# One weight array and one 3 MB transfer per expert in a two-block transformer kernel on Trainium2

### Which function is being tuned?

```python
def expert_block(args):
    xe, e = args
    return (jax.nn.silu(xe @ w_gate_l[e]) * (xe @ w_up_l[e])) @ w_down_l[e]

yb = lax.map(expert_block, (xb, block_e)).reshape(n_slots, d)
routed = jax.ops.segment_sum(yb * slot_w[:, None].astype(yb.dtype), slot_tok, num_segments=t + 1)[:t]
shared = (jax.nn.silu(xt @ w_sh_gate_l) * (xt @ w_sh_up_l)) @ w_sh_down_l
return (routed + shared).reshape(b, l, d)
```

### Which lines change?

The host lays out each expert's gate, up and down as one array `w_gd` of 6144 float32 per partition (24 KB) instead of the two arrays `w_gu` (4096) and `w_dn` (2048). On chip, a place is one tile of 6144, of which `GUB` and `DNB` are views at the same addresses as before. `load` has one wait and one transfer, and all of PE's waits for weights name the one semaphore that is left for each place. The overflow loop does the same.

```diff
-    for _ in range(3):
-        GUB.append(ar(4096).rearrange("p (k n) -> p k n", k=8))
-        DNB.append(ar(2048).rearrange("p (k n) -> p k n", k=2))
+    places = [ar(6144) for _ in range(3)]
+    GUB = [w[:, 0:4096].rearrange("p (k n) -> p k n", k=8) for w in places]
+    DNB = [w[:, 4096:6144].rearrange("p (k n) -> p k n", k=2) for w in places]
...
-    came_gu, came_dn = [S.dma(f"gu{i}") for i in range(3)], [S.dma(f"dn{i}") for i in range(3)]
+    came_w = [S.dma(f"gu{i}") for i in range(3)]
...
         if n >= 3:
-            freed(e, n, "gu")
-        e.dma_start(GUB[r], I["w_gu"][bass.ds(ex, 1)][0] if w else I["w_gus"]).then_inc(*came_gu[r].up(w))
-        if n >= 3:
             freed(e, n, "dn")
-        e.dma_start(DNB[r], I["w_dn"][bass.ds(ex, 1)][0] if w else I["w_dns"]).then_inc(*came_dn[r].up(w))
+        e.dma_start(places[r], I["w_gd"][bass.ds(ex, 1)][0] if w else I["w_gds"]).then_inc(*came_w[r].up(w))
...
-                e.wait_ge(*came_gu[place_of(w)].at(w))
+                e.wait_ge(*came_w[place_of(w)].at(w))
...
-                e.wait_ge(*came_dn[place_of(w)].at(w))
+                e.wait_ge(*came_w[place_of(w)].at(w))
...
-            e.dma_start(GUB[place_of(None)], I["w_gu"][bass.ds(ex, 1)][0]).then_inc(o["w"], 16)
-            e.dma_start(DNB[place_of(None)], I["w_dn"][bass.ds(ex, 1)][0]).then_inc(o["w"], 16)
+            e.dma_start(places[place_of(None)], I["w_gd"][bass.ds(ex, 1)][0]).then_inc(o["w"], 16)
...
-            e.wait_ge(o["w"], i * 32 + 32)
+            e.wait_ge(o["w"], i * 16 + 16)
```

More of the change, by code:

```diff
@@ L1854, in experts @@
     ar(4096)
-    GUB, DNB = [], []
-    for _ in range(3):
-        GUB.append(ar(4096).rearrange("p (k n) -> p k n", k=8))
-        DNB.append(ar(2048).rearrange("p (k n) -> p k n", k=2))
+    places = [ar(6144) for _ in range(3)]
+    GUB = [w[:, 0:4096].rearrange("p (k n) -> p k n", k=8) for w in places]
+    DNB = [w[:, 4096:6144].rearrange("p (k n) -> p k n", k=2) for w in places]
     K.after_ring = ar.at
@@ L1970, in pe @@
         x.then_inc(*mm.up("route"))
-        e.wait_ge(*came_gu[2].at(0))
+        e.wait_ge(*came_w[2].at(0))
         shared_gu(e, 0)
@@ L2063, in shared_y @@
         if n == 0:
-            e.wait_ge(*came_dn[2].at(0))
+            e.wait_ge(*came_w[2].at(0))
         else:
@@ L2361, in ov_sp @@
     def ov_sp(e, k):
-        freed(e, k, "gu")
         freed(e, k, "dn")
@@ L3540, in gu @@
         return np.stack([g, u], 4).reshape(-1, 8, 128, 512).transpose(0, 2, 1, 3)
-    A["w_gus"] = gu(f("w_sh_gate"), f("w_sh_up"))[0]
-    A["w_gu"] = gu(f("w_gate")[0], f("w_up")[0])
     dn = lambda m: m.reshape(-1, 2, 128, 1024).transpose(0, 2, 1, 3)
-    A["w_dns"] = dn(f("w_sh_down"))[0]
-    A["w_dn"] = dn(f("w_down")[0])
+    both = lambda a, b: np.concatenate([a.reshape(-1, 128, 4096), b.reshape(-1, 128, 2048)], 2)
+    A["w_gds"] = both(gu(f("w_sh_gate"), f("w_sh_up")), dn(f("w_sh_down")))[0]
+    A["w_gd"] = both(gu(f("w_gate")[0], f("w_up")[0]), dn(f("w_down")[0]))
     A["ctx_2"] = f("ctx_2")[0]
```

### What did one profiled run look like?

The page is one execution under the profiler, slowest core; times in us unless marked ns, Lnnn a source line. Parts: engine busy times, 40 slices in busy tenths (PEclk is TensorE's granted clock), DMA queues, the critical chain, the costliest instruction groups (busy, mean ns, idle before and its releaser), DMA issues.

```text
span 2944.7 us, 37367 instructions
## 1 busy us (share of the span) xinstructions
PE 2654.1 (90%) x15685; PEld 1314.7 (45%) x15685; DVE 863.6 (29%) x1541; ACT 445.3 (15%) x987; POOL 479.3 (16%) x386
## 2 busy tenths in 40 slices
PE   7998899999999899999999799978988888888896
PEld 4545667744445454444454344643322223323232
DVE  2045456521144411111111268641211111111212
ACT  2013233211022111111111211610000000000001
POOL 0002433402001243443334101010000000000000
PEclk9999899999999999999999899988999999999999
DMA  5110356322224699999999622448999999999996
GB/s 238 57 57 0 126 188 194 127 114 108 86 82 157 231 386 386 370 353 346 364 376 370 232 103 79 155 181 348 425 427 426 425 427 426 425 428 425 425 427 290
DMA packets 107006, 794.47 MB, mean 270 GB/s; under 512 B 20098, under 2 KB 20482, under 8 KB 55384
## 3 DMA queue, kind: packets, MB, share of 16 engines
q1 hardware_dynamic: 81352, 744.03, 62.3%
q0 software_dynamic: 23648, 39.65, 5.5%
q10 hardware_dynamic: 1840, 8.40, 0.7%
HBM read 769.63 MB, written 39.91 MB: 275 GB/s over the span
## 4 chain that ended last, share of the span: by engine, by line
PE 58%; DMA 28%; DVE 9%; issue 2%; ACT 1%; SPq 0%; POOL 0%; POOLq 0%; ACTq 0%; DVEq 0%
DMA arena<-in_w_down 15%; DMA yd<-arena 8%; PE b L3279 8%; PE b L2024 5%; PE b L1583 5%; PE b L579 4%; DMA arena<-h2d,arena 3%; PE b L3294 3%; DVE arena L2763 3%; PE b L2038 3%; PE b L581 3%; PE b L3319 3%; PE b L1650 2%; PE b L1601 2%; PE b L722 1%
## 5 line engine op out<-in xcount | busy, mean ns | idle before, releaser
L3279 PE MATMUL b<-arena 128*64 128x512 f32 x2048 | 451.7, 598 | 27.1 <-DMA arena<-in_w_up 13.8
L2024 PE MATMUL b<-arena 128*64 128x256 f32 x3072 | 355.6, 384 | 5.3 <-DMA arena<-in_w_gu 4.0
L3279 PEld LDWEIGHTS b<-arena 128*64 128x64 f32 x2048 | 155.2, 137 | 317.3 <-issue 273.0
L3294 PE MATMUL b<-arena 128*64 128x512 f32 x1024 | 233.5, 600 | 60.7 <-DMA arena<-in_w_down 45.1
L2024 PEld LDWEIGHTS b<-arena 128*64 128x64 f32 x3072 | 213.0, 137 | 116.9 <-issue 4.6
L2340 POOL DMA_INDIRECT yd<-arena x96 | 152.2, 1586 | 336.2 <-ACT arena L2122 134.8
L2038 PE MATMUL b<-arena 128*64 128x512 f32 x768 | 186.0, 605 | 0.7 <-issue 0.7
L2297 DVE TENSOR_TENSOR arena<-arena,b 128x128 f32<-128x128 f32 x96 | 27.8, 290 | 518.4 <-ACT arena L2115 470.2
L3294 PEld LDWEIGHTS b<-arena 128*64 128x64 f32 x1024 | 72.6, 137 | 220.3 <-issue 117.0
L3417 DVE TENSOR_TENSOR arena<-arena,b 128x512 f32<-128x512 f32 x32 | 20.6, 685 | 476.1 <-PE b L3279 476.1
L1583 PE MATMUL b<-arena 128*128 128x512 f32 x370 | 159.4, 592 | 0.8 <-DVE arena L1405 0.8
(11 more groups left out here) (500 smaller groups left out, 3100.7 us busy)
## 6 DMA issues: line engine op xcount, KB each, us to landing
arena<-in_w_gu SPq DMA_DIRECT2D x65, 2048.0 KB, 8.3
arena<-in_w_down SPq DMA_DIRECT2D x54, 2048.0 KB, 34.6
arena<-in_w_gate SPq DMA_DIRECT2D x48, 2048.0 KB, 38.6
arena<-in_w_up SPq DMA_DIRECT2D x47, 2048.0 KB, 38.7
arena<-in_w_dn SPq DMA_DIRECT2D x65, 1024.0 KB, 11.0
arena<-in_w_mod SPq DMA_DIRECT2D x80, 512.0 KB, 4.2
arena<-in_w_in SPq DMA_DIRECT2D x18, 2048.0 KB, 8.6
arena<-in_w_up SPq DMA_DIRECT2D x34, 1024.0 KB, 37.0
```

The costliest lines, as they stand in the source:

```text
L2024: x = e.matmul(ps[i % 2][64 * j:64 * j + 64, 0:256], XGT[i % 2][:, k % 4, (k // 4) * 64:(k // 4) * 64 + 64], GUB[place_of(w)][:, k, j * 25 ...
L3279: x = e.matmul(ps[b + c][64 * hf:64 * hf + 64, :], XS[:, kb, (n % 2) * 64:(n % 2) * 64 + 64], w[kb % 2][:, u * 512:u * 512 + 512], start=( ...
L3294: x = e.matmul(p[64 * hf:64 * hf + 64, :], H[:, c * 4 + j, hi * 64:hi * 64 + 64], w[i // 2][:, (i % 2) * 1024 + hf * 512:(i % 2) * 1024 + ...
```

### How fast was the old version?

| | us |
|---|---|
| median of 3 runs | 2948.34 |
| lowest and highest of them | 2946.80, 2956.97 |
| profiled execution | 2946.47 |
| its span, first to last instruction | 2944.7 |
| PE busy | 2654.1 (90%) |
| PEld, DVE, ACT, POOL busy | 1314.7, 863.6, 445.3, 479.3 |
| mean granted TensorE clock | 0.975 of full |

### What did the forecast say?

The prediction took PE and the DMA engines, shared by weights and tokens, as both full. It added 8.0 + 1.6 + 0.9 = 10.5 us to the profiled 2946.47 us, forecasting 2957 us, range 2942 to 2995.

### What happened to the run time?

Run time stayed within half a per cent, up by 0.5%.

| | before | with the change |
|---|---|---|
| median, us (8 runs each) | 2954.93 | 2967.88 |
| profiled execution, us | 2946.47 | 2961.84 |
| its span, us | 2944.7 | 2960.2 |
| ratio | 1 | 1.005, 95% interval 1.0039 to 1.0061 |

The kernel is slower by 0.5%, about 15 us; one run of the changed kernel, of 5474.88 us, was disturbed and has no part in the ratio (it does stand in the median, which is 2967.67 without it). The profiled spans differ by 15.5 us too, and all of it lies between the first and the last block of the stage: from the start of block 0's gate/up matmuls to that of block 95's PE took 638.0 us before and takes 653.5 now.

What follows compares the result with a forecast made beforehand.

Steps and rivals of the forecast that it cites:

- SP: On SP, one issue of about 0.33 us and one wait fewer for each of 65 loads, put at zero.
- How late: In a pair of expert loads, the second lands 21.4 us after the first's issue, wanted at 18.96: 2.4 us late.
- is paid once: In the pairs, the 2.4 us lateness does not recur; afterwards each of 31 pairs loses only 0.05 us.
- the 1.6 us counted twice: Behind a long PE wait, 32 matmuls run 1.6 us slower; counted at the stage's start and behind the overflow loop.
- Gather waits near 18 us: Sign of being right: PE's waits for gathered tokens in the stage stay near their earlier 18.4 us.
- rival 3: Faster: in the stage, later weights leave DMA time to gathers; 18.4 us of waits go, 0.9 come: 2929 us; chance 0.07.
- 8.0 + 1.6: Loss in the expert loads: 4.0 us of lateness counted twice, plus 0.05 us in each of 31 pairs.
- The overflow loop: Behind the loop, block 50's load lands 3.5 us later and the next expert's 2.5; 0.9 us in all.
- rival 1: Tokens starve across the stage, getting fewer turns beside larger weight packets: 68 us, about 3015 us in all; chance 0.23.
- Rival 2: Larger packets bring weights in time, tokens catch up in pauses; only the overflow loop costs, +0.9, 2947 us; chance 0.22.
- within: Whole kernel not told from no change at 0.5% of the median, 14.7 us: from 2934 to 2963 us; chance 0.56.
- slower: Whole kernel over 2963 us, told from no change at 0.5% of the median; chance 0.38.

Runs made afterwards that it cites:

- the kernel with entries 34 to 36 early: The change, but the three loads behind the overflow loop have an early gate/up transfer and a second semaphore again; ratio to before 1.0031, stage 645.7 us.

### Why was the prediction right, and where its steps were not?

- *SP.* No run tests the price of SP's issue and wait by itself; the other terms leave 0.4 of the 15.5 us.
- *Which load is late.* The second of each pair, as worked out; the first one never, apart from the loop.
- *How late: right. How often: a step that failed.* The sum let the second load of a pair land 2.4 + 19.0 = 21.4 us after the first one's issue. In the 14 pairs from 1030 us to the loop it took 20.2 to 21.9 us, 21.0 in the mean (12.3 and 13.7 us from issue to landing for the two, in the median, where about 12 and 15 were forecast). So 9.5 us for a load was a good figure. Wrong was that the lateness "is paid once", because the next pair's transfer "follows without a gap". PE's wait puts off all that PE does behind it, and so the issue of the second load (7.50 us behind the first in the rows above, not 6.32) and of the next pair (12.62 us behind that). So there is a gap: between two pairs the weights' queue had fewer than 4 of the 16 engines for 1.2 to 3.5 us, in each of these 14 cases, and the next pair was late anew. Two waits in a row make up what the load is late by: 1.12 + 1.26 = 2.4 us here, and 21.4 - 18.96 = 2.4 by the prediction's own figures, thus 1.2 us in every pair. Measured are 23.7 / 26 = 0.9. Waits in every pair were among the prediction's signs of being wrong. In return the matmuls behind the pair waits (0.3 to 2.1 us) took 3.67 us as ever; the 1.6 us counted twice were not paid there.
- *Gather waits near 18 us.* Wrong: they vanished. In the gap between the pairs the tokens had nearly all of the DMA engines (99.8% in the rows above) and caught up. This was rival 3's gain, and it came along with the loss: 23.7 - 18.4 = 5.3 us net in the pairs, where the sum had 8.0 + 1.6.
- *The overflow loop: the other step that failed.* "The next expert's load waits for POOL and goes out at 1347.55 either way" took POOL's end for given. POOL waited for a scatter, and that for the load that the change had moved beside it. 8.5 us instead of 0.9, and the kernel with entries 34 to 36 early gets 7.8 of them back. What rival 1 said of the whole stage, tokens held up by the weights, is seen at this one place.
- *Rival 2* was half right: one transfer of 24 KB rows does bring the weights sooner, against the same waits with two transfers (a stage of 653.5 and 679.8 us), not against the kernel before.
- *Packets.* That the two queues had nearly as many packets was said to fit turns taken packet by packet. With the change it is 3881 against 8892 in 270 us. The counts follow from how the transfers are cut and say nothing of turns.
- *The sum.* 10.5 us forecast, 15.5 in the profile: 5.3 and 8.5 as above; 1.3 at block 0 and the rest of 0.4 were not looked into. That the forecast came so near is in part luck: the pairs cost less than it said, as the gather waits went, and the loop cost more. Its 2957 us started from a run of 2946.47, 8.5 under the median of the eight runs. And 0.5% slower lies on its own line between "within" (0.56) and "slower" (0.38).

### What carries over to other kernels?

Where the DMA engines are full, merging transfers is a change of deadlines: look at the window that is left for the larger load, beside the traffic that it will share the engines with. Ask also whether a delay heals before the next load. Here a wait of PE put off the next issues by as much, and a load that came 2 us late cost about 1 us in 26 pairs of 31. Moving a large load later, look at what is issued just behind it: here a small transfer that something waited for took 9.8 us instead of 3.7. And in these runs a wait that was taken away from one of two streams on full engines came back at the other.

### What did the runs show of the hardware that was not expected?

How an expert's 3 MB were cut changed who got the DMA engines, with the same waits and the same bytes. As one transfer of 24 KB rows, two of 16 and 8 KB and three of 8 KB, the stage took 653.5, 679.8 and 690.8 us, and while both queues had transfers in flight the tokens had 15, 27 and 27% of the DMA time. Whether the length of the rows or the number of transfers does it, these runs do not tell apart.
